# Order of half-height matmuls in a two-layer encoder trunk: alternating between the row halves, or one half after the other

## The edit

In `outputs` the loop over the two row halves moves from the inside to the outside: all eight half-height matmuls of g = 0 come first, then the eight of g = 1. In the gates the loop over the two parts also moves out of the loop over the two banks of 512 columns, and the wait for the tanh that frees the banks is split: with half = 0 each of the last two parts waits for the part that used its banks, with half = 1 only the fourth part waits.

```diff
             for g in range(2):
                 for m in range(4):
                     nc.tensor.matmul(out(g, m), s.toep[b % 2][:, 2 * m + g, :], s.us[b % 2][:, 2 * m + g, :], start=m == 0, stop=False)
-            for m in range(4):
-                for i in range(2):
-                    for g in range(2):
-                        rows = slice(64 * g, 64 * g + 64)
+            for g in range(2):
+                rows = slice(64 * g, 64 * g + 64)
+                for m in range(4):
+                    for i in range(2):
                         last = nc.tensor.matmul(out(g, m), s.ck[i][rows, 4 * b + m, 1:9, :].rearrange("p k c -> p (k c)"), s.before[i][m // 2][rows, m % 2, :], start=False, stop=m == 3 and i == 1)
-                        if m == 3 and i == 1:
-                            last.then_inc(made, 1)
+                last.then_inc(made, 1)
...
-        for j in range(2):
-            yield at["gates"][j]
-            if half == 0 and j == 0:
+        for i, (j, part) in enumerate(((0, 0), (0, 1), (1, 0), (1, 1))):
+            if not part:
+                yield at["gates"][j]
+            if half == 0 and i == 0:
                 pe.wait_ge(started, 1)
                 pe.wait_ge(halved, 3)
                 pe.wait_ge(co.convolved, 5)
                 pe.wait_ge(co.r7_loaded, co.r7_loads)
-            if j:
-                pe.wait_ge(tanhed, 1 if half else 2)
-            cols = slice((x.b0 + j) * P, (x.b0 + j + 1) * P)
+            cols, rows_ = slice((x.b0 + j) * P, (x.b0 + j + 1) * P), slice(64 * part, 64 * part + 64)
+            if half and i == 3:
+                pe.wait_ge(tanhed, 1)
+            if not half and i >= 2:
+                pe.wait_ge(tanhed, i - 1)
             for h in range(2):
-                for part in range(2):
-                    rows_ = slice(64 * part, 64 * part + 64)
-                    last = nc.tensor.matmul(banks(2 * j + part)[:, h, :], x.w2a2[rows_, cols], x.wa[rows_, h * 512:(h + 1) * 512], start=True, stop=True)
-                    if h:
-                        last.then_inc(made, 1)
+                last = nc.tensor.matmul(banks(i)[:, h, :], x.w2a2[rows_, cols], x.wa[rows_, h * 512:(h + 1) * 512], start=True, stop=True)
+            last.then_inc(made, 1)
```

## The program it belongs to

```
def s5_ssm(u, ...):                       # per group of 16 channels: 64 complex states
    bu_re = einsum('bcgj,gpj->bcgp', u_i, bb_re)      # and bu_im
    s = associative scan of the states over the chunk, plus powers times the carried state
    y = einsum('bcgp,gjp->bcgj', s_re, c_re) - einsum('bcgp,gjp->bcgj', s_im, c_im)

def rwkv7_time_mix(r, k, v, wd, ad, w0, w2, a0, a2, ...):
    w = -softplus(-(w0 + tanh(wd) @ w2)) - 0.5
    decay = exp(-exp(w))
    a = sigmoid(a0 + ad @ a2)
    ...                                   # delta-rule state, group norm, bonus
```

## Where the time went without the edit

| | before |
|---|---|
| time, median of 3 runs | 1436.52 us (1435.04 to 1440.44) |
| profiled execution: its time, its span | 1436.52 us, 1434.7 us |
| TensorE busy | 1265.1 us (88%) |
| VectorE busy | 898.4 us (63%) |
| ScalarE busy | 480.5 us (33%) |
| GpSimd busy | 307.2 us (21%) |

### Profiler output for the unedited kernel

How to read it: one execution, slowest core, us unless ns; L and a number is a source line. 1 busy time by engine, 2 the same in 40 slices (tenths; PEclk the granted TensorE clock), 3 DMA queues, 4 the chain that set the end, 5 groups by cost and what they waited for, 6 DMA issues and landing times. The chain is left out here.

```text
span 1434.7 us, 20569 instructions
## 1 busy us (share of the span) xinstructions
PE 1265.1 (88%) x8466; PEld 1048.4 (73%) x8466; DVE 898.4 (63%) x1194; ACT 480.5 (33%) x823; POOL 307.2 (21%) x156
## 2 busy tenths in 40 slices
PE   5999999999868988986999999999943698889698
PEld 4577788887658966875888888887712577889587
DVE  5266862871066657327997756686988888375931
ACT  5234335231326662113243312225462312222400
POOL 2222211321013345003222212222400400000510
PEclk9999999999989989999999999999975699999899
DMA  6212111330120031431233341611200000010523
GB/s 195 46 45 56 47 34 45 103 113 21 64 105 2 1 119 44 147 97 36 88 112 97 99 109 45 184 59 40 79 15 1 1 1 2 6 55 2 219 75 116
DMA packets 117559, 97.79 MB, mean 68 GB/s; under 512 B 37017, under 2 KB 102681, under 8 KB 117337
## 3 DMA queue, kind: packets, MB, share of 16 engines
q1 hardware_dynamic: 103832, 77.45, 18.2%
q10 hardware_dynamic: 13632, 19.01, 4.1%
HBM read 70.23 MB, written 24.51 MB: 66 GB/s over the span
## 5 line engine op out<-in xcount | busy, mean ns | idle before, releaser
L172 PE MATMUL banks<-xt_lo,w_hi 128*128 128x512 f32 x816 | 322.5, 395 | 6.3 <-POOL w_lo L521 6.2
L173 PE MATMUL banks<-xt_hi,w_lo 128*128 128x512 f32 x816 | 319.1, 391 | 0.0
L174 PE MATMUL banks<-xt_hi,w_hi 128*128 128x512 f32 x816 | 318.8, 391 | 0.0
L521 POOL TENSOR_TENSOR w_lo<-features,w_hi 128x1024 fp32r<-128x1024 f32 x55 | 149.7, 2723 | 498.9 <-ACT w_hi L531 498.9
L172 PEld LDWEIGHTS banks<-xt_lo,w_hi 128*128 128x128 f32 x816 | 154.1, 189 | 41.6 <-POOL w_lo L521 6.7
L174 PEld LDWEIGHTS banks<-xt_hi,w_hi 128*128 128x128 f32 x816 | 154.0, 189 | 32.8
L173 PEld LDWEIGHTS banks<-xt_hi,w_lo 128*128 128x128 f32 x816 | 154.1, 189 | 31.1
L580 ACT ACTIVATE temporaries<-banks 128x1024 f32<-128x1024 f32 x47 | 56.0, 1192 | 305.8 <-PE banks L174 297.1
L172 PE MATMUL banks<-xt_lo,eout_mh 128*128 128x512 f32 x128 | 52.5, 410 | 11.1 <-DVE xt_lo L1693 5.7
L172 PE MATMUL banks<-xt_lo,oout_mh 128*128 128x512 f32 x128 | 51.1, 399 | 12.0 <-DVE xt_lo L1693 12.0
L300 PE MATMUL banks<-temporaries,features 128*128 128x128 f32 x256 | 36.9, 306 | 27.2 <-DVE temporaries L277 27.2
(11 more groups left out here) (501 smaller groups left out, 2554.9 us busy)
## 6 DMA issues: line engine op xcount, KB each, us to landing
features<-in_even_w_in SPq DMA_DIRECT2D x26, 512.0 KB, 3.8
features<-in_odd_w_in SPq DMA_DIRECT2D x25, 512.0 KB, 4.5
features<-in_x SPq DMA_DIRECT2D x8, 512.0 KB, 7.8
even_gates<-temporaries ACTq DMA_DIRECT2D x8, 512.0 KB, 2.6
features<-even_gates SPq DMA_DIRECT2D x8, 512.0 KB, 9.3
features<-in_even_w_out SPq DMA_DIRECT2D x8, 512.0 KB, 3.6
temporaries<-in_x SPq DMA_DIRECT2D x8, 512.0 KB, 4.8
h_between_layers<-features SPq DMA_DIRECT2D x8, 512.0 KB, 3.1
```

What stands on the lines that cost most here:

```text
L172: nc.tensor.matmul(out, w[0], x[1], start=start, stop=False)
L173: nc.tensor.matmul(out, w[1], x[0], start=False, stop=False)
L174: return nc.tensor.matmul(out, w[0], x[0], start=False, stop=stop)
L521: nc.gpsimd.tensor_tensor(wl[n % 2], wr[n % NW], wh[n % 2].bitcast(F32), ALU.subtract).then_inc(low, 1)
```

## On the chip

Change in run time: +0.58%.

| | before | after |
|---|---|---|
| time, median of 20 runs | 1441.40 us (1435.04 to 1454.07) | 1450.82 us (1446.00 to 1462.26) |
| ratio | | 1.0058 (95% interval 1.0040 to 1.0076) |
| span of the profiled execution | 1434.7 us | 1446.6 us |
| mean granted clock in it | 0.942 | 0.933 |

The kernel became slower by 0.58%, 8.4 us of 1441.40; the medians are 9.4 us apart. Ratios here leave out executions more than 1.5% above the fastest of the same kernel, and are not quotients of the medians. The quickest runs are 11.0 us apart (1435.04 and 1446.00 us). The median before, over twenty runs, is 4.9 us above that of the first three, 1436.52 us.

The account below looks back on a forecast made before the run. TensorE was taken to set the pace where the change acts. Output blocks 6.0 us plus gates 0.3 us gave 6.3 us, from 1436.5 to 1442.8 us, with a range of 1438.5 to 1446.5 us.

Parts of the forecast that it names:

- the lost overlap: S5 output blocks: half-height records take 3.0 to 3.6 us instead of 1.8, about 1.5 us more, four times, 6.0 us.
- 0.3 us in the gates: First half's two gates: 0.1 to 0.4 us each for runs of four records; second half's gates should cost nothing.
- The overlap around a change of half: Output blocks: a long run goes at its half's pace, some three records overlapping at the change; 28 or 29 steps.
- way to no slowdown: Output blocks: engine queues deep enough for 16 records keep both halves busy whatever the order; time stays at 1436.5 us.
- the base of the sum: Whole kernel before the change: 1436.5 us, to which the forecast added 6.3 us.
- time added in the filled stretch: Projection, S5 work and first gates, TensorE busy 342.51 of 348.00 us: added time comes out nearly one for one.

## Review

### Why the prediction was wrong: right on the lost overlap, wrong on the base and on what a delay costs at the end

The prediction said that grouping the half-height matmuls by row half takes away their overlap in the four output blocks, 6.0 us, and costs 0.3 us in the gates, and set 1436.5 + 6.3 = 1442.8 us, with a range up to 1446.5 us. The kernel took 1450.82 us against 1441.40 us before, a ratio of 1.0058 (1.0040 to 1.0076).

**The main cause** of the slowdown is the lost overlap in the output blocks. A block's 32 half-height records took 16 steps of 112 ns before and take 29 after; up to the next group that is 3.43 us instead of 1.98, four times: 5.8 us, in a stretch in which TensorE is busy 346.57 of 352 us and waits for nearly nothing. With only that part of the change the kernel ran at 1.0046 of the time before (1.0014 to 1.0079); with only the gates' part at 0.9984 (0.9943 to 1.0025).

**The overlap around a change of half**, read from a run of the same kind in a later inversion, was said to be some three records and the block 28 or 29 steps. That held: three steps are shared, and the block is 29. The prediction's way to no slowdown, an engine that keeps both halves busy over sixteen records of one of them, is thereby out. With the half changing after every four records instead of every two as before, the block took 17 steps, and the kernel 1441.71 us, 0.9977 of the time before (0.9942 to 1.0013). So runs of four records keep nearly all of the overlap; the gates' new runs are of four records too, and they lost nothing. Lengths between four and sixteen were not run. The Trainium skill, TensorE: Matmul & The Clock Gate, "Part 3: Packing small matmuls — row/col tiling", says that weight loads overlap with matmuls in flight only when the row group differs, and that matmuls start and end in program order. The trace after the change differs from the second statement. At the change of half in the fourth block, four records start from 895.88 us on, two of each half, and the next four, again two of each half, from 896.10 us on; the first half's two of these stand in the program ahead of the second half's two of the earlier four. So the second half does start early, but only beside the last three or four of the first half's sixteen records.

**The sizes** of the blocks and gates were close: a step was 112 ns where 107 to 124 were allowed, and a block 1.45 us longer where 1.5 was forecast. The gates were put at 0.3 us and showed 0.0 us (1.99 us before, 2.00 us after for eight records). Together 6.3 us forecast, 5.8 us found; as a ratio 1.0044 forecast, which lies in the measured interval.

**The steps that failed** are two: the base of the sum, and the statement that time added in the filled stretch comes out at the end nearly one for one. The time missed the forecast by 8.0 us. Three runs had given a base of 1436.52 us and twenty gave 1441.40 us, so 4.9 us of the 8.0 have nothing to do with the change. The other 3.1 us are what the medians are apart, 9.4 us, beyond the 6.3 of the forecast. That a delay there needn't come out one for one was shown with the old order everywhere: six extra matmuls on one row half ahead of each output block are worth 6.7 us, and the kernel took 1.0096 of the time before (1.0064 to 1.0129), which is 9.2 to 18.6 us.

The range failed with them, since it was drawn as if the rest of the program stood still. Behind the changed stretch come stages in which TensorE is busy about nine tenths of the time, and its granted clock there differs from one execution to the next. Of 35 executions of the kernel before, 21 took 1436.8 to 1444.0 us and 14 took 1446.75 to 1456.5 us, the latter with mean clocks of 0.926 to 0.937. A profiled execution of the kernel with only the gates changed spent 67.0 us between two instructions of VectorE's program, one in the second inversion and one in the group norm, where the profile before spent 56.0, with the clock down to 0.50 to 0.67 in parts of it, while that kernel's median was not above the one before. A range that ends 3.7 us above its middle could not hold that.

**The other 2.6 us** of the 8.4, beyond the 5.8 in the blocks, are not settled. In the profile after the change there are stretches at lower clock behind 1150 us (0.50 and 0.88 where the profile before has 0.90 and 1.00); but the kernel with runs of four records shows one of them too (58.2 us between two instructions of VectorE in the second inversion, 58.1 after the whole change and 53.6 before), at a time no longer than before. And an execution with only the output blocks changed, of 1445.53 us, shows no such loss: 53.6 and 56.0 us between the same instructions, as before. Delays of about the same size with the old order gave 1.0075 (1.0036 to 1.0114) for five extra matmuls a block and 1.0096 (1.0064 to 1.0129) for six, of which the delay itself is 0.4 to 0.5%. So the new order isn't needed for such an excess: a delay alone brings it with six, and a lower clock goes with it, 0.926 to 0.933 in all twelve runs; with five the interval also holds the bare delay. Since the interval for this change holds 1.0040, chance in the runs may be part of its excess, although even the quickest runs of the two kernels are 11.0 us apart. Which delays meet a lower clock, and why, no run here shows.

### What to carry to other kernels

Matmuls on disjoint row halves should alternate, or change half after at most a few. Here, where a float32 matmul is two records, four records in a row cost one step of sixteen, and of sixteen in a row only three steps were shared. Read the run length from the loop nest, since the busy time of single records (272 ns in both orders) doesn't show it: count records per line of the timeline, or the time from the first start to the next group. And where a later stage is dense but not full for TensorE, take many runs before trusting a base to a third of a per cent, and give the range the spread of the runs: a delay of 5.8 us came out as 5.4 us in one execution, and one of 6.7 us as 13.8 us over twelve.

### What was not expected of the hardware

- The excess over a delay: 6.7 us of extra matmuls made the kernel 13.8 us slower (9.2 to 18.6), with the mean granted clock at 0.926 to 0.933.
- The size of what one stage can lose to the clock in a single execution: 11 us beyond 56 between two instructions of VectorE's program.
- In runs of a single half, a half-height record of 128 columns takes 112 ns, in the output block and ahead of the full-height matmuls alike: four, ten and twelve extra records took 0.64, 1.31 and 1.53 us, 112 ns for each one more, on top of some 0.2 us. A full-height one takes 117 to 124 ns.
